# Hybrid attention and MoE layer on one core: the last tile's read-back sums move from TensorE to GpSimd

### Which function is being tuned?

```python
def hier_moe(h, w_group, b_group, w_expert, b_expert, w_gate, w_up, w_down):
    ...
    top_v, top_i = lax.top_k(e_logits, TOP_K_INNER)          # 2 experts for each token
    comb = g_w * jax.nn.softmax(top_v, axis=-1)              # and their 2 weights
    ...
    for e in range(N_EXPERTS):
        hid = jax.nn.silu(t @ w_gate[e]) * (t @ w_up[e])
        out = out + combine[:, e:e + 1] * (hid @ w_down[e])
    return out.reshape(B, S, D)

    x = x + hier_moe(h2, ...)
    return rmsnorm(x, ln_f)
```

### What was edited?

The two diagonal matrices, which VectorE built, and the four diagonal products on TensorE are gone. GpSimd, after its last scatter and ahead of the inverse roots of the last norm, multiplies each of tile 3's two read-back rows by its weight in place and adds it to `x2`: two operations over 128x1024 for each k. VectorE waits for the last of them (`s_add3` at 4) before it adds tile 3's banks, and ahead of the `crowded` branch.

```diff
-        diagonal = sc[:, 3, 0:2 * P].rearrange("p (k t) -> p k t", k=2)
...
-        s_gate, s_asked = map(sem, ("s_gate", "s_asked"))
+        s_gate, s_asked, s_add3 = map(sem, ("s_gate", "s_asked", "s_add3"))
...
+            pool.wait_ge(s_choice, 1)
+            for k in range(2):
+                pool.wait_ge(s_yg[2 * (NT - 1) + k], 16)
+                y = ybuf[NT - 1][:, k, :]
+                pool.tensor_scalar(y, y, comb[:, NT - 1, k:k + 1], None, ALU.mult).then_inc(s_add3, 1)
+                pool.wait_ge(s_add3, 2 * k + 1)
+                pool.tensor_tensor(x2[:, NT - 1, :], y, x2[:, NT - 1, :], ALU.add).then_inc(s_add3, 1)
             for i in range(NT):
                 pool.wait_ge(s_sq3, i + 1)
                 inverse_root(rs[:, 2, i:i + 1], ms[:, 2, i:i + 1], 1.0).then_inc(s_rs3, 1)
...
             for i, half in last_order:
                 o = bank[last_bank[(i, half)]]
                 cols = slice(half * 512, (half + 1) * 512)
-                if i == NT - 1:
-                    for k in range(2):
-                        pe.wait_ge(s_yg[2 * i + k], 16)
-                        pe.matmul(o[:], diagonal[:, k, :], ybuf[i][:, k, cols], start=(k == 0), stop=False)
                 pe.wait_ge(s_ylast, half + 1)
-                pe.matmul(o[:], choiceT[:, i, :], yrow[:, 1, cols],
-                          start=(i < NT - 1), stop=True).then_inc(s_comb, 1)
+                pe.matmul(o[:], choiceT[:, i, :], yrow[:, 1, cols], start=True, stop=True).then_inc(s_comb, 1)
...
-            for k in range(2):
-                link(dve.tensor_scalar(diagonal[:, k, :], ident[:], comb[:, NT - 1, k:k + 1], None, ALU.mult))
...
             def chosen(i):
+                if i == NT - 1:
+                    dve.wait_ge(s_add3, 4)
                 for half in range(2):
                     dve.wait_ge(s_comb, last_order.index((i, half)) + 1)
...
             with dve.If(crowded):
                 dve.wait_ge(s_fin, 2 * (NT - 1))
+                dve.wait_ge(s_add3, 4)
```

### What did one profiled run look like?

One profiled execution on the slowest core, in us unless ns is written; L12 is line 12 of the kernel. 1 busy time (PEld: TensorE's weight loads), 2 busy tenths in 40 slices (PEclk: granted clock), 3 DMA queues, 4 the chain that ended last, 5 costly groups with the idle time before them and its releaser, 6 DMA issues.

```text
span 631.5 us, 7363 instructions
## 1 busy us (share of the span) xinstructions
PE 558.6 (88%) x2668; PEld 292.3 (46%) x2668; DVE 202.3 (32%) x641; ACT 143.5 (23%) x358; POOL 54.6 (9%) x85
## 2 busy tenths in 40 slices
PE   3999999999998999899999699998777778689875
PEld 2744446644675654444555456543222223235432
DVE  1212233345554552333657831131000000000147
ACT  3200223322342461323222212121010111111202
POOL 3000000000000000000000120211111111110103
PEclk9999999999998999999999869999888889799988
DMA  8599690200007001521014659999999999999983
GB/s 307 163 308 342 240 331 1 66 1 1 1 7 327 2 1 67 220 80 68 33 48 183 270 215 423 356 361 420 418 417 417 417 415 415 419 410 384 414 324 143
DMA packets 49779, 148.92 MB, mean 236 GB/s; under 512 B 9182, under 2 KB 21486, under 8 KB 41428
## 3 DMA queue, kind: packets, MB, share of 16 engines
q1 hardware_dynamic: 40924, 140.05, 57.5%
q0 software_dynamic: 4464, 8.10, 3.4%
q10 hardware_dynamic: 4360, 0.36, 0.6%
HBM read 140.36 MB, written 16.29 MB: 248 GB/s over the span
## 4 chain that ended last, share of the span: by engine, by line
PE 68%; DMA 20%; DVE 4%; issue 2%; SPq 2%; POOL 1%; ACT 1%; DVEq 0%; POOLq 0%; ACTq 0%
DMA ring<-in_w_up_dram 18%; PE bank_P L903 17%; PE bank_S L1096 9%; PE bank_P L1000 8%; PE bank_P L914 7%; PE bank_S L942 4%; PE bank_T L957 3%; PE bank_S L1076 3%; PE bank_O L977 2%; PE bank_P L907 2%; PE bank_O L1148 2%; PE bank_P L1148 2%; DMA ring<-in_w_in_dram 2%; SPq L379 1%; PE bank_S L1018 1%
## 5 line engine op out<-in xcount | busy, mean ns | idle before, releaser
L903 PE MATMUL bank_P<-hT,ring 128*128 128x512 f32 x256 | 120.7, 605 | 0.0
L1096 PE MATMUL bank_S<-ring,gb 128*64 128x512 f32 x352 | 88.5, 661 | 29.5 <-DMA ring<-in_w_up_dram 17.3
L1096 PEld LDWEIGHTS bank_S<-ring,gb 128*64 128x64 f32 x352 | 27.5, 152 | 90.2 <-issue 90.2
L732 ACT ACTIVATE sc<-sc,negmax 128x128 f32<-128x128 f32 (+3 forms) x80 | 44.3, 554 | 102.8 <-DVE negmax L1424 102.7
L903 PEld LDWEIGHTS bank_P<-hT,ring 128*128 128x128 f32 x256 | 45.2, 191 | 46.0 <-issue 44.4
L1424 DVE CUSTOM_DVE_ANT_0 sc<-bank_S,gb 128x128 f32<-128x128 f32 (+3 forms) x80 | 36.3, 489 | 80.3 <-PE bank_S L942 39.4
L1000 PE MATMUL bank_P<-ring,xo 128*128 128x512 f32 x128 | 59.2, 597 | 0.0
L914 PE MATMUL bank_P<-ring,hT 128*128 128x256 f32 x192 | 48.0, 394 | 1.8 <-DMA ring<-in_w_in_dram 1.2
L1577 DVE COPY sc<-bank_S 128x256 f32<-128x256 f32 x16 | 6.8, 424 | 130.0 <-PE bank_S L1104 130.0
L681 ACT ACTIVATE pt<-bank_T 128x128 f32<-128x128 f32 (+3 forms) x64 | 27.3, 429 | 66.2 <-PE bank_T L957 65.9
L914 PEld LDWEIGHTS bank_P<-ring,hT 128*128 128x128 f32 x192 | 35.7, 196 | 11.6 <-issue 6.0
(11 more groups left out here) (206 smaller groups left out, 581.0 us busy)
## 6 DMA issues: line engine op xcount, KB each, us to landing
ring<-in_w_gate_dram SPq DMA_DIRECT2D x30, 1024.0 KB, 12.9
ring<-in_w_up_dram SPq DMA_DIRECT2D x30, 1024.0 KB, 19.1
ring<-in_w_down_dram SPq DMA_DIRECT2D x30, 1024.0 KB, 22.0
ring<-in_w_in_dram SPq DMA_DIRECT2D x11, 1024.0 KB, 13.8
ring<-in_w_out_dram SPq DMA_DIRECT2D x4, 1024.0 KB, 10.7
y_scratch<-junk SPq DMA_DIRECT2D x1, 4096.0 KB, 16.8
ring<-y_scratch SPq DMA_DIRECT2D x8, 512.0 KB, 8.9
gb<-table_scratch SPq DMA_DIRECT2D x3, 1024.0 KB, 8.7
```

The lines of the kernel that those rows point to most:

```text
L732: act.activation(e, e, ACT.Exp, bias=negmax[:, t:t + 1], scale=-1.0, accum_out=lsum[:, t:t + 1]).then_inc(s_exp, 1)
L903: last = pe.matmul(o[:], w[:, step, (g % 2) * P:(g % 2 + 1) * P], hT[:, step, :], start=(step == 0), stop=(step == KC - 1))
L1096: last = pe.matmul(half_of(sbank[j], z), x_of(c), gate_up(b)[:, c, :, :], start=(c == 0), stop=(c == KC - 1))
```

### What were the times without the change?

| | |
|---|---|
| median of 3 runs | 634.27 us (632.67 to 635.24) |
| the profiled execution | 633.27 us |
| its span | 631.5 us |
| TensorE matmul busy | 558.6 us (88%) |
| VectorE busy | 202.3 us (32%) |
| ScalarE busy | 143.5 us (23%) |
| GpSimd busy | 54.6 us (9%) |
| DMA | 148.92 MB, mean 236 GB/s |
| mean granted TensorE clock | 0.959 of full speed |

### Faster or slower?

The edit cost 1.2% of the run time.

The changed kernel took 639.3 us, the median of 6 runs (638.41 to 641.68), beside 632.96 us before (631.49 to 635.24, 6 runs). The ratio is 1.0117, with a 95% interval of 1.0093 to 1.0142: slower by 6 to 9 us. The ratio is not the quotient of the two medians, which lie 6.3 us or 1.00% apart. The profiled execution took 641.44 us, its span is 639.7 us.

A forecast was written before the change was run, and what follows sets the result against it. The tail bounds it: GpSimd's work, done at 622.1 to 624.5 us, plus 3.5 us of root, scaling and additions ends tile 3 at 625.6 to 628.0 instead of 624.52, likeliest 2.9 us later: 637.2 us, range 635.0 to 639.8.

The forecast's parts named there:

- The direction: Whole kernel: slower, VectorE finishing tile 3 likeliest 2.9 us later; chances faster 0.03, within 0.5% 0.53, slower 0.44.
- What the removed products were worth: Tile 3 on TensorE: without four diagonal products it ends some 3.5 us earlier, VectorE near 623.5, 1.0 us gained.
- When GpSimd can start: Tile 3's read-backs: the last lands near 618.4 us, the one before it near 617.
- How long GpSimd works: Four GpSimd operations on 128x1024: product about 1.2 us, addition 1.2 to 2.4; with 0.3 for hand-overs, 5.1 to 7.5.
- What follows GpSimd's end: Behind GpSimd's work: root about 0.9 us, scaling of tile 0 1.27, tile 3's additions 1.3; together 3.5 us.
- the rest of the tail: Behind tile 3's additions: unchanged in length, following VectorE's later finish.

### Why was the prediction wrong?

**The cause.** The kernel lost 1.17% (0.93% to 1.42%) because four GpSimd operations over 128x1024 take 10.5 us, come behind the last rows read back from HBM, and stand ahead of the inverse roots that VectorE waits for. VectorE had idled at most 1 us there before, and idles 7.87 us after the change; from the issue of the first read-back to the last scaling it is 31.09 us, against 24.09. With the same four operations added to the old kernel, on a buffer that nobody reads and with no product moved, it idled 7.88 us, the same stretch took 31.04 us, and the kernel took 0.77% (0.54% to 1.00%) longer than the old one (its trace issued the first read-back 2.05 us earlier than the old one's, which makes its loss in time the smaller; why is open). With one of the two rows left out, the stretch from GpSimd's first operation to the last scaling shrank by 5.24 us, the length of what was left out (2.85 + 2.35 us), and the kernel was at 1.0039 (1.0020 to 1.0058) of the old one. With the same sums on VectorE, two fused operations of 2.67 us together, the kernel was at 1.0021 (0.9991 to 1.0050) of the old one.

**The direction right, the size less than half.** The prediction said slower by 2.9 us, 637.2 us beside 634.27, which is 0.46%. It held a change within 0.5% for likeliest, at 0.53, and gave a larger loss 0.44. The loss was 1.17%, clear of that bound. The median of 639.3 us does lie in the stated range of 635.0 to 639.8, but only because the kernel before came out faster, 632.96 us over six runs: beside it the median is 6.3 us more, over twice the 2.9. Beside the 634.27 us from which the range was worked out, the ratio, 1.0093 to 1.0142, would make 640.2 to 643.3 us.

**What the removed products were worth, right.** It said 1.0 us, since VectorE's own work would bind once TensorE ended 3.5 us earlier. With tile 3's sums left out altogether, VectorE reached its last scaling 17.44 us after its last copy of hidden rows, against 18.46 us in the kernel before: 1.0 us. In the time of that kernel, ratio 0.9991 (0.9971 to 1.0012), such a gain can't be told from nothing.

**When GpSimd can start, right.** It put the landing of tile 3's first row near 617 us. In the changed kernel's trace it landed at 618.45, where the first read-back was issued 1.16 us later than before: 617.3 us on the time scale of the old trace. The second row never held GpSimd up.

**How long GpSimd works: the step that failed.** The prediction priced a multiplication over 128x1024 at 1.2 us, from a pass of another kind (a selection over 128x512, 0.60 us), and the additions at 1.2 to 2.4 us each. The multiplications took 2.85 us each and the additions 2.35. The additions lie at the upper end given; the multiplications, 1.65 us each too cheap, alone account for 3.3 us. The sum was 5.1 to 7.5 us and is 10.54. The one-input operation was taken for the cheap one, and it is the dearer of the two. The Trainium skill (GPSIMD Engine Reference, section 3.1) has 4497 ns for a float32 addition of 2048 elements; half of it, 2.25 us as an estimate, is close to the 2.35 us measured here.

**What follows GpSimd's end, right.** It said 3.5 us from there to the end of tile 3's additions: root, scaling of tile 0, two additions. From 629.16 to 632.69 it is 3.53 us. Nor did the rest of the tail change: from the end of tile 3's additions to the last scaling it was 3.11 us before and is 3.10 us after. With the measured durations in the same sum, 617.3 (the landing) + 0.2 (to GpSimd's start) + 10.54 + 3.53 = 631.6 us against 624.52, a loss of 7.0 us: inside the 6 to 9 us that the ratio gives.

**What was not the cause.** That tile 0's scaling stands ahead of tile 3's additions costs the additions 2.15 us, but turning the two round moved the last scaling by 0.4 us only and left the time at 1.0098 (1.0078 to 1.0119) of the old kernel's: the four roots then queue on GpSimd. Nor did an earlier start by itself win the time back: with tile 3's rows read back first GpSimd began some 8 us earlier than in the changed kernel, and the kernel still took 1.0089 (1.0071 to 1.0108) of the old one's time. The rows of tiles 0 to 2 then landed later, so VectorE's six sums began 2.7 us later, and beside GpSimd they took 12.50 us in place of 7.86. Not tried was a division of GpSimd's work that keeps clear of both VectorE's sums and the roots.

### What carries over to other kernels?

Before work is moved to an engine with idle time, price it there by an operation of the same kind and size, and if the trace has none, let the range be as wide as that ignorance; here taking the products from TensorE was worth 1.0 us, the sums took GpSimd 10.5 us, and the net loss in the tail was 7.0 us. Ask next what that engine does in order behind the new work and who waits for it: here an inverse root of 0.6 us carried the whole delay to VectorE, which added the same two rows itself in 2.67 us.

### What did the runs show of the hardware that was not expected?

GpSimd's multiplication of 128x1024 float32 by a scalar of each partition took 2.84 to 2.86 us wherever none of VectorE's fused sums ran beside it, in place or into another buffer, with VectorE adding from the banks beside it (the first one of the kernel after) or idle (the second). Its addition of two tensors took 2.34 to 2.36 us. So the one-input operation was slower by 0.5 us.

VectorE's fused sums, with both tensors in SBUF, and GpSimd's operations slow each other. Where they met, with tile 3's rows read first, two of VectorE's operations took over 3.3 us instead of 1.28, and GpSimd's took up to 3.81 us instead of 2.85. VectorE's additions from a bank, with one tensor in PSUM, met a GpSimd multiplication in the kernel after and kept their 0.68 us. The Trainium skill (SBUF — State Buffer, "SBUF: two separate sides") describes this as a pair of ports under an exclusive lock, taken for a whole instruction, which a VectorE operation with two SBUF inputs needs against a GpSimd operation that reads SBUF. Two sums agree: the one of 3.33 us ended 1.10 us after GpSimd's first addition did, the one of 3.35 us 1.08 us after the second. Two others do not. One ran from 617.69 to 619.82, wholly beside GpSimd's second multiplication (616.67 to 620.48), and took 2.13 us; the next began at 619.75, beside the same multiplication, and took 1.27 us, as if alone. So a sum waited out an addition here, but not this multiplication; why is open.
